# Modulation rows of the first stage: four k-tiles in four column strips of the TensorE array

**Trace summary.** The page is one execution under the profiler, slowest core; times in us unless marked ns, Lnnn a source line. Parts: engine busy times, 40 slices in busy tenths (PEclk is TensorE's granted clock), DMA queues, the critical chain, the costliest instruction groups (busy, mean ns, idle before and its releaser), DMA issues.

```text
span 3812.7 us, 32506 instructions
## 1 busy us (share of the span) xinstructions
PE 2292.7 (60%) x9670; PEld 1563.8 (41%) x9670; DVE 2474.1 (65%) x3389; ACT 360.6 (9%) x832; POOL 1176.0 (31%) x671
## 2 busy tenths in 40 slices
PE   8999999999997998997789998700000000000000
PEld 1485555557886885445678735600000000000000
DVE  0135767676994123555640014989999999999998
ACT  0122222221100000002310100100000000000000
POOL 0000111111000000000000000048888887888884
PEclk9999999999998998998899999955555555555555
DMA  9434566667443441003334433369999999999997
GB/s 369 153 122 179 216 239 228 233 229 273 148 172 133 150 147 56 23 22 114 118 114 150 180 129 114 151 255 422 422 422 422 422 422 404 422 422 422 422 422 303
DMA packets 153143, 930.65 MB, mean 244 GB/s; under 512 B 43265, under 2 KB 43554, under 8 KB 45286
## 3 DMA queue, kind: packets, MB, share of 16 engines
q0 software_dynamic: 88000, 633.51, 40.7%
q1 hardware_dynamic: 65068, 296.22, 21.5%
HBM read 902.34 MB, written 27.33 MB: 244 GB/s over the span
## 4 chain that ended last, share of the span: by engine, by line
PE 47%; DVE 17%; issue 13%; POOL 12%; DMA 8%; SPq 1%; DVEq 0%; POOLq 0%; ACT 0%; ACTq 0%
PE bank L474 18%; PE bank L535 14%; POOL arena L1686 12%; DMA arena<-peer_v_in,arena 4%; PE bank L779 3%; DVE arena L1223 3%; DVE arena L1226 3%; PE bank L451 2%; DMA arena<-peer_u_in,arena 2%; DVE arena L1568 2%; PE bank L652 1%; DVE arena L1575 1%; DMA arena<-w_ada_in 1%; PE bank L725 1%; PE bank L682 1%
## 5 line engine op out<-in xcount | busy, mean ns | idle before, releaser
L474 PE MATMUL bank<-arena 128*128 128x256 f32 x4608 | 1007.3, 380 | 30.3 <-ACT arena L919 23.4
L474 PEld LDWEIGHTS bank<-arena 128*128 128x128 f32 x4608 | 875.4, 191 | 152.0 <-issue 26.9
L1686 POOL DMA_INDIRECT arena<-peer_u_in,arena x256 | 523.9, 2046 | 881.2 <-DVE arena L1541 752.1
L1575 DVE SCALAR_TENSOR_TENSOR arena<-arena 128x2048 f32<-128x2048 f32 x256 | 602.0, 2352 | 36.6 <-DMA arena<-peer_v_in,arena 7.2
L1568 DVE CUSTOM_DVE_ANT_0 arena<-arena 128x2048 f32<-128x2048 f32 x256 | 587.1, 2293 | 44.7 <-DMA arena<-peer_u_in,arena 25.5
L1686 POOL DMA_INDIRECT arena<-peer_v_in,arena x256 | 549.2, 2145 | 99.8 <-issue 79.7
L535 PE MATMUL bank<-arena 128*128 128x512 f32 (+1 forms) x1536 | 556.3, 522 | 0.0
L535 PEld LDWEIGHTS bank<-arena 128*128 128x128 f32 x1536 | 290.7, 190 | 258.8 <-issue 241.8
L1150 DVE CUSTOM_DVE_ANT_0 arena<-arena 128x2048 f32<-128x2048 f32 x64 | 146.6, 2290 | 138.7 <-DMA arena<-w_ada_in 138.7
L1639 POOL DMA_DIRECT2D arena<-w_ada_in x64 | 34.4, 537 | 615.5 <-DVE arena L1150 422.4
L1252 DVE TENSOR_SCALAR arena<-arena 128x256 f32<-128x256 f32 (+1 forms) x48 | 16.9, 353 | 226.4 <-PE bank L615 167.7
(11 more groups left out here) (249 smaller groups left out, 2136.9 us busy)
## 6 DMA issues: line engine op xcount, KB each, us to landing
arena<-w_in_in SPq DMA_DIRECT2D x144, 1024.0 KB, 4.8
arena<-w_ada_in POOLq DMA_DIRECT2D x64, 1024.0 KB, 5.1
arena<-w_ada_in SPq DMA_DIRECT2D x16, 2048.0 KB, 10.1
arena<-w_branch_in SPq DMA_DIRECT2D x32, 1024.0 KB, 4.8
rec_scr<-arena POOLq DMA_DIRECT2D x16, 1024.0 KB, 4.9
arena<-rec_scr SPq DMA_DIRECT2D x16, 1024.0 KB, 8.6
arena<-w_out_in SPq DMA_DIRECT2D x8, 2048.0 KB, 8.8
arena<-w_q_in SPq DMA_DIRECT2D x16, 1024.0 KB, 4.8
```

The costliest lines, as they stand in the source:

```text
L474: m = mm(bank[b][:, 0:SEQ], wring[:, slot, k, :], src[:, k, 0:SEQ], start=(k == 0), stop=(k == KT - 1))
L1575: stt(y_acc[:, t, :], ring[:, e % 8, :], coef[:, e:e + 1], y_acc[:, t, :], ALU.mult, ALU.add).then_inc(sem("ring_used"), 1)
L1686: pool.indirect_dma_start(ring[:, e % 8, :], None, a[table], bass.IndirectOffsetOnAxis(ap=ids[:, e:e + 1].bitcast(U32), axis=0)).then_inc( ...
```

**Starting point.**

| | before |
|---|---|
| time, median of 3 runs (lowest to highest) | 3819.06 us (3817.68 to 3819.18) |
| span of the profiled execution, first to last instruction | 3812.7 us |
| TensorE busy | 2292.7 us (60%) |
| VectorE busy | 2474.1 us (65%) |
| line 451, modulation rows, TensorE busy (256 instructions) | 114.6 us |
| mean DMA rate over the span | 244 GB/s |

**Task.**

```python
mod = jax.nn.silu(c) @ w_ada[l] + b_ada[l]            # c: (1, 2048), w_ada: (2048, 12288)
mod_c = jax.nn.silu(c_ctx) @ w_ada[l] + b_ada[l]
sh1, sc1, g1, sh2, sc2, g2 = jnp.split(mod[:, None, :], 6, axis=-1)
sh1c, sc1c, g1c, sh2c, sc2c, g2c = jnp.split(mod_c, 6)
h = x * (1.0 + sc1) + sh1
hc = xc * (1.0 + sc1c) + sh1c
proj = h @ w_in[l]
proj_c = hc @ w_in[l]
...
```

**Patch.** The 16 k-tiles of a row sum go in turn to four strips of 32 output partitions of the same bank, four partial sums instead of one. The stationary operand becomes 32 columns wide (two of conditioning, thirty of zeros, in a buffer that VectorE clears first). The copy out of PSUM takes all 128 partitions and adds no bias; the turning matmul takes all 128 partitions and a constant `strip` with ones at p % 32 == s, so that it also adds the four partial sums. The bias comes in as columns, and `modulate` adds it.

```diff
@@ -50,7 +50,7 @@
 for _n, _w in (("ident", 128), ("ones", 128), ("blockones", 128), ("low_half", 128), ("high_half", 128),
                ("cum_f", 128), ("cum_b", 128), ("tri_f", 64), ("tri_b", 64), ("mask_above", 64),
                ("mask_below", 64), ("cos", 512), ("sin", 512), ("icos", 512), ("isin", 512),
-               ("iota16", 16), ("not_first", 1)):
+               ("iota16", 16), ("not_first", 1), ("strip", 2)):
     CONST_COLS[_n] = (_at, _at + _w)
     _at += _w
 CONST_W = _at
@@ -88,6 +88,7 @@
     put("isin", two(np.sin(ang.T) / SEQ))
     put("iota16", np.arange(16)[None, :])
     put("not_first", p > 0)
+    put("strip", p % 32 == np.arange(2)[None, :])
     return t
 
 
@@ -146,6 +147,8 @@
         ada_ring = area(R0, 4, 8 * N1).rearrange("p s (k n) -> p s k n", k=8)
         ada_row = area(R0 + 24576, 4, 2 * N1).rearrange("p g (w n) -> p g w n", w=2)
         cond = area(52600, KT, 2)
+        cond_wide = area(R0 + 16384, KT, 32)
+        bada = area(R0 + 16896, KT, 2)
         adac = area(52640, 64)
         badac = area(52704, 64)
         cond_row = area(R0 + 22240, D)
@@ -303,7 +306,7 @@
         @block.sync
         def _(sp):
             sp.dma_start(cond, a["cond"]).then_inc(sem("cond_in"), 16)
-            sp.dma_start(ada_row[0:2].rearrange("p g w n -> p (g w n)"), a["b_ada1"].partition_broadcast(2)).then_inc(sem("bada_in"), 16)
+            sp.dma_start(bada, a["b_ada1"]).then_inc(sem("bada_in"), 16)
 
             for s in range(4):
                 sp.dma_start(ada_ring[:, s], a["w_ada1"][s]).then_inc(sem(f"slot_in{4 + s}"), 16)
@@ -442,14 +445,16 @@
             pe.wait_ge(sem("cond_done"), 1)
 
             def ada_rows(i):
+
                 for w in range(2):
                     pe.wait_ge(sem("row_done"), i * 2 + (w + 1))
                     for half in range(2):
                         s = 2 * w + half
                         pe.wait_ge(sem(f"slot_in{4 + s}"), i * 16 + 16)
                         for k in range(8):
-                            m = mm(bank[w][0:2, :], cond[:, half * 8 + k, :], ada_ring[:, s, k, :],
-                                   start=(half == 0 and k == 0), stop=(half == 1 and k == 7))
+                            j = k % 4
+                            m = mm(bank[w][32 * j:32 * j + 32, :], cond_wide[:, half * 8 + k, :], ada_ring[:, s, k, :],
+                                   start=(half == 0 and k < 4), stop=(half == 1 and k >= 4))
                         m.then_inc(sem("ada_used"), 1)
 
             def ada_turn(i):
@@ -457,8 +462,8 @@
                 pe.wait_ge(sem("cols_done"), i + 1)
                 for w in range(2):
                     for e in range(4):
-                        m = mm(bank[2][:, 4 * e + 2 * w:4 * e + 2 * w + 2], ada_row[0:2, i, w, e * P:(e + 1) * P],
-                               const("ident")[0:2, 0:2], start=True, stop=True)
+                        m = mm(bank[2][:, 4 * e + 2 * w:4 * e + 2 * w + 2], ada_row[:, i, w, e * P:(e + 1) * P],
+                               const("strip"), start=True, stop=True)
                 m.then_inc(sem("cols_ready"), 1)
 
             ada_rows(0)
@@ -810,7 +815,8 @@
             for name in ("rooted", "k_copied", "sc_copied"):
                 act.sem_inc(sem(name), 1)
             act.wait_ge(sem("cond_in"), 16)
-            af(cond, cond, ACT.Silu).then_inc(sem("cond_done"), 1)
+            act.wait_ge(sem("cond_zero"), 1)
+            af(cond_wide[:, :, 0:2], cond, ACT.Silu).then_inc(sem("cond_done"), 1)
             act.wait_ge(sem("gating_step"), 1)
             for d in range(2):
                 v = ab.rearrange("p t (d k h) -> p t d k h", d=2, k=2)
@@ -1022,6 +1028,7 @@
             tt, stt, ts = v.tensor_tensor, v.scalar_tensor_tensor, v.tensor_scalar
             for name in ("v_copied", "gram_used", "fil_used", "normed", "inv_used", "prod_done", "mix_added"):
                 dve.sem_inc(sem(name), 1)
+            v.memset(cond_wide, 0.0).then_inc(sem("cond_zero"), 1)
             v.memset(eps6, 1e-6)
             v.memset(eps5, 1e-5)
             dve.sem_inc(sem("cols_done"), 1)
@@ -1032,16 +1039,16 @@
             def ada_bias(i):
                 for w in range(2):
                     dve.wait_ge(sem("ada_used"), i * 4 + 2 * w + 2)
-                    r = ada_row[0:2, i, w, :]
-                    tt(r, bank[w][0:2, :], r, ALU.add).then_inc(sem("row_done"), 1)
+                    v.tensor_copy(ada_row[:, i, w, :], bank[w][:, :]).then_inc(sem("row_done"), 1)
 
             def modulate(i):
 
                 dve.wait_ge(sem("cols_ready"), i + 1)
                 c4 = cols[:, 4 * i:4 * i + 4]
                 v4 = bank[2][:, 0:16].rearrange("p (k w s) -> p k w s", k=4, w=2)
-                v.tensor_copy(c4[:, :, 0, :], v4[:, :, 0, :])
-                ts(c4[:, :, 1, :], v4[:, :, 1, :], 1.0, None, ALU.add).then_inc(sem("cols_done"), 1)
+                b_ = lambda w: bada[:, 4 * i:4 * i + 4, w:w + 1].broadcast_to([P, 4, 2])
+                tt(c4[:, :, 0, :], v4[:, :, 0, :], b_(0), ALU.add)
+                stt(c4[:, :, 1, :], v4[:, :, 1, :], 1.0, b_(1), ALU.add, ALU.add).then_inc(sem("cols_done"), 1)
                 dve.wait_ge(sem("cols_done"), 1 + i + 1)
                 for k in range(4 * i, 4 * i + 4):
                     for s in range(2):
@@ -1744,7 +1751,7 @@
     w_ada, b_ada = i["w_ada"][0], i["b_ada"][0]
 
     o["w_ada1"] = f(w_ada[:, :2 * D].reshape(2, 8, P, 2, 4, N1).transpose(4, 3, 0, 2, 1, 5).reshape(16, P, 8, N1))
-    o["b_ada1"] = f(b_ada[:2 * D].reshape(2, 4, N1).transpose(1, 0, 2).reshape(-1))
+    o["b_ada1"] = f(b_ada[:2 * D].reshape(2, KT, P).transpose(2, 1, 0))
     o["w_ada2"] = f(w_ada[:, 2 * D:].T.reshape(64, P, D))
     o["b_ada2"] = f(b_ada[2 * D:].reshape(64, P).T)
     o["c_row"] = f(c)
```

**Predicted.** The prediction took the modulation rows at the kernel's start to be bound by DMA, then TensorE, and by DMA after the change. 31 us saved less 3 us for the clock gave 3819 - 28 = 3791 us, range 3783 to 3806.

**Effect.** Run time went down by 0.72%.

The kernel takes 3791.90 us with the change (median of 4 runs, 3789.23 to 3794.77), 3819.12 us without it (median of 4, 3817.68 to 3821.48). The ratio is 0.9928, 95% interval 0.9914 to 0.9942: 27.2 us less.

A forecast was written before the change was run, and what follows sets the result against it.

The forecast's parts named there:

- That the stage before is bound first by DMA, up to 60 us, and then by TensorE: Modulation rows before the change: DMA limits at 427 to 454 GB/s up to 60 us, then TensorE, 0.43 us an instruction.
- That strips overlap: Line 495, alternating between two strips: 0.03 us a step against 0.054 us for 64 columns, so strips run side by side.
- That the overlap is about a factor of two, 3.4 us a tile, because the two instructions of a call hold each other up: Modulation rows: a call's two instructions on one strip probably wait for each other, so a 2 MB tile takes about 3.4 us.
- That the factor doesn't matter, since 4.9 us a tile of DMA becomes the limit: Modulation rows: 3.4 us of TensorE a tile is below DMA's 4.9 us at 430 GB/s, so DMA becomes the limit.
- That the queue is done with 39.4 MB near 97 us and the last tile adds 3 to 5 us, rows at 101 us: Loads of `w_ada`, tokens and constants at 430 GB/s: rows end near 101 us instead of 131.7, 31 us less.
- That a lower clock in the turning matmuls and the gating projection gives back about 3 us: Behind the rows: TensorE waiting between tiles lowers its granted clock, which may cost 3 us in turning matmuls and line 489.
- That what this stage gains reaches the end whole: From line 489, the gating projection, to the kernel's end: all later work hangs on it, so the gain should arrive whole.
- The sum: Whole kernel: 31 us less at the rows, 3 us back to the clock, 3819 - 28 = 3791 us.

**Why the prediction was right.**

Predicted were 3791 us, in a range from 3783 to 3806; measured were 3791.9 us. The gain of 27.2 us was forecast as 28. The mechanism was right; that the sum came so close is in part luck, as some of its terms were off in opposite directions (below).

The main cause: k-tiles sent to different strips of 32 output partitions run side by side on TensorE. A 2 MB tile of `w_ada` costs it 1.92 us at the full clock instead of 6.9 us, so the stage changes from one bound by TensorE to one bound by DMA, and its rows end at 99.45 us instead of 131.7 us. With everything of the change kept but a single strip, the kernel took 3821.37 us, the same as before (ratio 1.0003, interval 0.9993 to 1.0012).

Point by point:

- *That the stage before is bound first by DMA, up to 60 us, and then by TensorE*: right in kind, but the chain stands on a load only until 43.64 us.
- *That strips overlap*, read from 16 small matmuls on two strips that took 0.03 us a step where 0.054 us was due: right. It was the one sentence on which the sign of the forecast hung, and it came from a group of 0.7 us.
- *That the overlap is about a factor of two, 3.4 us a tile, because the two instructions of a call hold each other up*: wrong. Four strips give 6.9 / 1.92 = 3.6; four stationary operands are loaded in each round of 0.43 us. The evidence was a pair of strips, which can't show more than two, and the reason given for stopping there was a guess. With two strips the tile takes 3.63 us; with four strips and two k-tiles in a row on each it takes 1.95 us, so neighbours on one strip don't hold up the others. The Trainium skill, in "TensorEngine Tiling (Array Packing)", Theoretical Speedup, gives a speedup of up to 4x where a small dimension is at most 32 (here the 32 stationary columns). The trace agrees, with 3.6 at the full clock.
- *That the factor doesn't matter, since 4.9 us a tile of DMA becomes the limit*: right, and this is why the wrong factor cost nothing. With two strips instead of four the kernel took 3790.97 us, with four 3791.90. With 1.6 MB of constants taken out from ahead of the tiles, the rows ended 3.5 us earlier.
- *That the queue is done with 39.4 MB near 97 us and the last tile adds 3 to 5 us, rows at 101 us*: the last tile started at 97.5 us and took 1.9 us, rows at 99.45 us. The saving up to here was 32 us instead of 31.
- *That a lower clock in the turning matmuls and the gating projection gives back about 3 us*: the right place, and about twice too much. From the end of the rows to the start of the gating projection, turning matmuls included, it was 7.9 us before and after. The gating projection took 16.78 us instead of 15.29, and the granted clock within it was 0.83 instead of 0.91. The clock is the reason: over the six kernels with a profile this projection is the longer, the lower the clock within it. The three with four strips, whose TensorE was at 0.67 to 0.84 from 60 to 100 us, took 16.2 to 16.8 us; the three others (before, one strip, two strips), at 1.00 there, 15.3 to 15.8. So 0.3 to 1.5 us goes with the low clock of the stage ahead. Another 0.8 us, not in the prediction, went in the first matmuls of line 528, line 523 before (6.58 us against 5.82, granted clock within them 0.56 against 0.63); they too took longer in the three kernels with four strips (6.3 to 6.6 us) than in the others (5.8 to 6.1). Why their clock still differs, some 50 us after the stage, was not tried.
- *That what this stage gains reaches the end whole*: in part. Of 32.2 us at the gating projection, 30.0 stood through the 16 heads; then 4.6 us went in the handover to the triangular solve, where loads of weights, a store to scratch and a reload follow one another on the chain. This stretch varied from 44.7 to 49.2 us over six profiles; two of the shorter ones (44.7 and 45.7 us) are of kernels with the early rows, and it lasted 47.2 us with a single strip as well. So it is more likely scatter of these transfers than a price of the change, but with one profile of each kernel that is not shown, and what sets it in a given execution was not tried.
- *The sum*: 31 us won and 3 handed back, forecast as 28, were in the pair of profiles 32.2 won, 1.5 and 0.8 handed back to the clock, 4.6 lost in the handover and some 0.3 behind it, 25.0 in all. The timed medians are 27.2 us apart. So the forecast is 0.8 us off the medians and 3 us off the profiles. It put the handover at nothing, and what the handover costs on average is not shown.

**What to carry to other kernels.**

Where a matmul has only a few stationary columns, split its contraction over strips of 32 output partitions and let a later matmul that is needed anyway add the strips; one TensorE pass then does the work of nearly four. Before paying for the last factor, set the engine's time per tile against the time that DMA takes to bring the tile: here 6.9 us against 4.9 meant that two strips (3.63 us) were enough, and that the next microseconds lie in the bytes ahead of the last tile. The last factor was not free either: with four strips TensorE waited longer for its tiles and was granted a lower clock, and the gating projection behind the stage took 16.2 to 16.8 us instead of 15.3 to 15.8.

**What the runs showed of the hardware.**

The granted clock differed with the number of strips, and the gating projection behind the rows took longer where it had been low (times from the timelines):

| kernel | granted clock, 60 to 80 and 80 to 100 us | gating projection | granted clock within it |
|---|---|---|---|
| before | 1.00, 1.00 | 15.27 us | 0.91 |
| one strip | 1.00, 1.00 | 15.84 us | 0.88 |
| two strips | 1.00, 1.00 | 15.58 us | 0.89 |
| four strips (the change) | 0.67, 0.77 | 16.77 us | 0.83 |
| four strips, two k-tiles in a row on each | 0.84, 0.78 | 16.17 us | 0.86 |
| four strips, constants behind the rows | 0.83, 0.80 | 16.27 us | 0.85 |

A wait alone did not keep the clock low. TensorE waited 10.84 us for the tile at 43.5 us with two strips and 12.77 us for the one at 43.7 us with four, and the clock from 40 to 60 us was 0.81 and 0.67; with two strips, where TensorE then worked 3.63 us on each tile, one every 4.8 to 5.0 us, it came back to 1.00. With the change a tile of 16 instructions took now 1.92 and now 3.64 us: the profile gives a clock of 1.00 for one of 1.92 us (53.5 to 55.5 us) and 0.50 for one of 3.64 us (43.7 to 47.4 us). For the very first tile (10.57 us) it gives 1.00 as well, which its 3.64 us contradict.

Four strips were fed equally well whether the calls turned round the strips or came two in a row for each (1.92 and 1.95 us). The Trainium skill, in "TensorE: Matmul & The Clock Gate", Part 3, The mechanism, states that matmuls start and end strictly in program order. Eight calls of two instructions, two calls in a row to each strip, could not then have filled four strips in each round of 0.43 us, as the first four instructions of a tile all go to one strip. With two in a row, the trace's records of single matmuls show four that start within 0.05 us and the next four 0.45 us after the first. That speaks against it for instructions on different strips, though the records don't name the strip.
